# Another order of combination, transposes and gather in the expert pairs of a two-block transformer kernel

### What does this kernel compute?

```python
def hierarchical_moe(h, w_rg, b_rg, w_re, b_re, w_gate, w_up, w_down):
    t = h.reshape(b * s, d)
    ...
    combine = jnp.sum(jax.nn.one_hot(expert_id, N_EXPERTS, dtype=jnp.float32) * w_top[..., None], axis=1).astype(t.dtype)
    hg = jnp.einsum('td,edf->tef', t, w_gate)
    hu = jnp.einsum('td,edf->tef', t, w_up)
    act = jax.nn.silu(hg) * hu * combine[:, :, None]
    y = jnp.einsum('tef,efd->td', act, w_down)
    return y.reshape(b, s, d)
# then: h = h + hierarchical_moe(...), and a last RMS norm
# TOP_K = 2, D_EXPERT = 256, D_MODEL = 1024, N_EXPERTS = 32
```

### What does the change do?

TensorE's program of a pair was: gate and up, gather, transposes, combination of the pair in front, down. It becomes: gate and up, combination of the pair in front, transposes, gather, down. VectorE's copy for the transposes goes ahead of the copy of the gathered rows.

```diff
@@ VectorE
                 if j:
                     y_lo(j - 1)
                 gate(j)
+                act_copy(j)
                 if j + 2 - j % 2 < NT:
                     rows_out(j // 2 + 1, j % 2)
-                act_copy(j)
@@ TensorE
                 gate_up(j)
                 if j == 0:
                     code_rows()
-                if j + 2 - j % 2 < NT:
-                    gather(j // 2 + 1, j % 2)
-                act_transposed(j)
                 if j == 1:
                     residual_in()
                 if j:
                     combine(j - 1)
+                act_transposed(j)
+                if j + 2 - j % 2 < NT:
+                    gather(j // 2 + 1, j % 2)
                 down(j)
```

### What does the profiler show before the change?

How to read it: one execution, slowest core, us unless ns; L and a number is a source line. 1 busy time by engine, 2 the same in 40 slices (tenths; PEclk the granted TensorE clock), 3 DMA queues, 4 the chain that set the end, 5 groups by cost and what they waited for, 6 DMA issues and landing times.

```text
span 1013.7 us, 19307 instructions
## 1 busy us (share of the span) xinstructions
PE 968.4 (96%) x7747; PEld 800.9 (79%) x7748; DVE 569.0 (56%) x1381; ACT 427.8 (42%) x652; POOL 516.9 (51%) x403
## 2 busy tenths in 40 slices
PE   5999999999999999999999998999989999999985
PEld 4878989989989999999978898979977655555542
DVE  7886667676564746764339983331224755554542
ACT  5465345435455765655454544334433211112212
POOL 3657655465986977766677549888642000000000
PEclk9999999999999999999999999999999999999997
DMA  7656442344565644342443235669256999999993
GB/s 286 212 206 246 167 145 106 104 140 173 193 257 195 209 172 160 125 153 100 164 166 114 95 115 177 235 246 360 94 210 256 420 419 420 418 420 418 421 420 145
DMA packets 33060, 230.20 MB, mean 227 GB/s; under 512 B 3792, under 2 KB 3920, under 8 KB 5840
## 3 DMA queue, kind: packets, MB, share of 16 engines
q1 hardware_dynamic: 31248, 220.88, 57.1%
q10 hardware_dynamic: 1728, 8.13, 2.2%
HBM read 275.66 MB, written 3.67 MB: 276 GB/s over the span
## 4 chain that ended last, share of the span: by engine, by line
PE 79%; DVE 9%; DMA 3%; ACT 3%; POOL 3%; issue 2%; ACTq 0%; DVEq 0%; SPq 0%
PE ps L2084 9%; PE ps L2085 9%; PE ps L2086 9%; PE ps L2031 8%; PE ps L2033 8%; PE ps L2032 8%; PE ps L2707 8%; PE ps L2719 4%; PE ps L2646 3%; POOL wlo L582 3%; DMA ring<-in_experts 2%; PE ps L2735 2%; PE ps L2151 1%; ACT whi L609 1%; PE ps L2166 1%
## 5 line engine op out<-in xcount | busy, mean ns | idle before, releaser
L582 POOL TENSOR_TENSOR wlo<-raw,whi 128x512 fp32r<-128x512 f32 (+1 forms) x397 | 515.8, 1333 | 248.9 <-ACT whi L609 248.8
L2084 PE MATMUL ps<-xhi,whi 128*128 128x256 f32 x896 | 260.7, 291 | 6.2 <-POOL wlo L582 4.9
L609 ACT ACTIVATE whi<-raw 128x2048 fp32r<-128x2048 f32 (+4 forms) x112 | 207.6, 1856 | 134.6 <-PE ps L2033 63.2
L2085 PE MATMUL ps<-xhi,wlo 128*128 128x256 f32 x896 | 253.8, 283 | 0.0
L2086 PE MATMUL ps<-xlo,whi 128*128 128x256 f32 x896 | 253.7, 283 | 0.0
L2084 PEld LDWEIGHTS ps<-xhi,whi 128*128 128x128 f32 x896 | 172.1, 192 | 9.1 <-POOL wlo L582 5.6
L2085 PEld LDWEIGHTS ps<-xhi,wlo 128*128 128x128 f32 x896 | 172.2, 192 | 1.3 <-issue 1.0
L2086 PEld LDWEIGHTS ps<-xlo,whi 128*128 128x128 f32 x896 | 172.0, 192 | 0.0
L2031 PE MATMUL ps<-whi,xhi 128*128 128x512 f32 (+3 forms) x330 | 130.5, 396 | 3.1 <-DVE xlo L1102 2.4
L2033 PE MATMUL ps<-whi,xlo 128*128 128x512 f32 (+3 forms) x330 | 125.9, 382 | 0.0
L2032 PE MATMUL ps<-wlo,xhi 128*128 128x512 f32 (+3 forms) x330 | 125.7, 381 | 0.0
(11 more groups left out here) (474 smaller groups left out, 1356.3 us busy)
## 6 DMA issues: line engine op xcount, KB each, us to landing
ring<-in_experts SPq DMA_DIRECT2D x144, 1024.0 KB
raw<-in_weights SPq DMA_DIRECT2D x112, 1024.0 KB, 4.8
x<-in_x SPq DMA_DIRECT2D x2, 512.0 KB, 4.6
mem<-in_mem ACTq DMA_DIRECT2D x2, 512.0 KB, 8.7
mem_parts<-xhi ACTq DMA_DIRECT2D x1, 1024.0 KB, 4.5
mem_parts<-xlo ACTq DMA_DIRECT2D x1, 1024.0 KB, 8.0
xhi<-mem_parts ACTq DMA_DIRECT2D x1, 1024.0 KB, 4.9
xlo<-mem_parts ACTq DMA_DIRECT2D x1, 1024.0 KB, 11.4
```

Source lines behind the costliest of these rows:

```text
L582: ins = pool.tensor_tensor(wlo[:, j, c], raw[:, j, c], whi[:, j, c].bitcast(f32), ALU.subtract)
L609: act.activation(whi[:, n % NSPL, 0:w], raw[:, n % NRAW, 0:w], ACT.Copy).then_inc(hi_ready, 1)
L2084: mm(o_, wh[:, k, cc], hi[:, k0 + r0 + k, :], start=first, stop=False, skip_group_check=True)
L2085: mm(o_, wl[:, k, cc], hi[:, k0 + r0 + k, :], start=False, stop=False, skip_group_check=True)
```

### How fast was the old version?

| | |
|---|---|
| time, median of 3 runs (lowest to highest) | 1019.09 us (1016.79 to 1021.56) |
| time of the profiled execution | 1017.23 us |
| its span | 1013.7 us |
| mean granted clock of TensorE, share of full speed | 0.991 |
| TensorE (PE) busy | 968.4 us, 96% |
| VectorE (DVE) busy | 569.0 us, 56% |
| ScalarE (ACT) busy | 427.8 us, 42% |
| mean DMA rate over the span | 227 GB/s |
| period of one pair in the middle of the expert stage, from one gate product's start to the next (888.04 and 896.19 us) | 8.15 us |

### What happened to the run time?

New time over old: 1.0058, so slower.

| | before | after |
|---|---|---|
| time, median (lowest to highest), 9 runs each, same chip | 1016.63 us (1014.11 to 1021.56) | 1021.13 us (1019.25 to 1024.99) |
| ratio to before, 95% interval | | 1.0058 (1.0037 to 1.0078) |
| time of the profiled execution, its span | 1017.23, 1013.7 us | 1019.25, 1017.1 us |
| mean granted clock of TensorE | 0.991 | 0.990 |
| first gate/up product of pair 0 | 792.49 us | 790.73 us |

The change made the kernel slower by 0.6%. The expert stage happened to begin 1.76 us earlier in the execution profiled after; nothing in front of it was changed. So the two traces are compared from the first product of pair 0 (pairs are counted from 0). Counted from there the end came 5.2 us later, and all of that is there by pair 3.

A forecast was written before the change was run, and what follows sets the result against it. The expert weights' transfers were taken to bound the expert stage. Steady pairs change nothing, slack takes up the first pair's wait, and only the last pair gains, 0.4 us: forecast 1018.7 us, range 1016.3 to 1021.2 us.

The forecast's parts named there:

- The combination also has its operand: Every pair's moved combination: VectorE's low part is made at 899.25, before the products end at about 899.8, so no wait.
- way to slower: In 22 pairs with a gather, TensorE stands 0.3 us: 6.6 us less 2.1 slack, about 1023.6 us; chance 0.04.
- The middle of the stage can slip by about 2 us: Mid expert stage: lateness or gain leaves the end unchanged, as the last pair's first product waits 2.10 us for weights.
- The first pair pays some 1 us of wait: Pair 0: no combination in front covers the gating wait, costing some 1 us, taken up by the last pair's 2.10 us.
- Both still fit: Each steady pair: combination (1.21 us) covers the 0.95 us first wait, gather (1.51 us) covers VectorE's copy; period stays.
- 0.4 us earlier at the last pair: Last pair, without gather: down starts 1.96 us after the last gate product instead of 2.34, if its weights have landed.

### Why was the prediction wrong?

It forecast 0.4 us less (1018.7 us, from a median of 1019.09 over three runs), and the kernel got slower by 0.58% (0.37 to 0.78%), 5.2 us in the profiled executions counted from pair 0. That the measured 1021.13 us still lies inside the forecast range of 1016.3 to 1021.2 us is luck: nine runs put the kernel before at 1016.63 us, 2.5 us under the median that the range was built on.

**The main cause.** In the third pair (pair 2) TensorE stands for 3.21 us before the combination, because VectorE's low part of pair 1's down output, which the combination reads, is not made yet. VectorE keeps its program's order and first makes the list of overflow experts (which experts have over 32 rows), 4.4 us of work that it has in pair 1 alone. Two shifts of the change meet here. In pair 1 the transposes and the gather now come behind the residual's products (3.1 us) and pair 0's combination (1.4 us), and VectorE, which copies both out before it starts its list, starts it that much later against TensorE. And in pair 2 the combination now comes right behind gate and up, not behind gather and transposes as well (1.45 + 0.26 us). TensorE's lateness then delays the next real load of weights, which refills a buffer that pair 3's first products set free, and the weights' stream, until then without a gap, loses 5.3 us. With the list taken out and all else as in the change the kernel took 1015.82 us, 0.9981 of before (0.9960 to 1.0002). With the old order in the first three pairs and the new one in the rest it took 1016.29 us, 0.9985 (0.9965 to 1.0004); with the new order in those three alone it took 1020.86 us, 1.0037 (1.0017 to 1.0056).

**"The combination also has its operand."** This is the step that failed: that the combination, moved ahead of gather and transposes, would find VectorE's low part ready in every pair, so that TensorE would wait for nothing. It was read from a pair in the middle of the stage, where VectorE's low part ends at 899.25 us and the products at 899.8, and taken for all pairs. It holds from pair 3 on. Pair 2 is different: the pair in front of it carries the residual's products on TensorE and the list on VectorE, each once. The forecast's way to slower, worth 4.5 us, had the right event, a combination that comes too early for its operand, but spread it thinly over 22 pairs (0.3 us each) where it sits in one (3.21 us). That its sum came near the measured loss is chance.

**"The middle of the stage can slip by about 2 us."** The forecast took the last pair's wait for its weights as room for lateness anywhere in the stage. That is wrong in its place and its size. The 2.10 us that the last pair waits for its weights are TensorE's slack at the last pair. A slip at pair 3 has another limit: there TensorE sets free the buffer that the next real load needs, and, by an estimate from four traces, only about 1.1 us of lateness cost nothing. TensorE came 6.6 us late to pair 3 (36.98 against 30.35 us after pair 0's start) and made up 1.0 us on the way. About half of that was in pair 22, which like the last has no gather: it had waited 0.96 us before its transposes and now waited 0.47 us before down. Had the transfers kept flowing, the last pair's wait could have taken up 2.1 us of the rest; because its weights came 5.7 us later too, it took up none, and waited 2.09 us once more.

**"The first pair pays some 1 us of wait."** It had no combination to cover the gating. The pair itself came out only 0.2 us longer, and not that way: 1.16 us of products that bring out the slots' codes cover the wait before the transposes, which started at 795.41 us with no idle row in front. Instead the gather now hides the copy, TensorE is through with down earlier, and it waits 1.47 us in one piece for VectorE before the product of the slots' weights, where it had waited 0.81 and 0.52 us with down between. In all four kernels with the new order in pair 0 gate and up of pair 1 then ran 5.35 us, with granted clocks of 0.50 and 0.73 in the windows 802:804 and 804:806 of the change's trace; in both kernels with the old order there it ran 3.66 us at 1.00. That costs TensorE 1.7 us. In the forecast there was no such term. Alone it leaves the time near that of before: two kernels have it without the wait in pair 2. The one with the residual's products and pair 0's combination put behind pair 1's gather took 1018.06 us, 1.0008 of before (0.9990 to 1.0026), and the one without the list 0.9981.

**"Both still fit", period of a pair 8.15 us.** The combination was to cover the gating and the gather the copy. Right: 8.15 us after as before, and the new order in pairs 3 to 23 alone showed no cost (0.9985).

**"0.4 us earlier at the last pair."** Right on TensorE's side: from the first half of gate and up to the end of the span it took 25.1 us in place of 25.6, and down started 1.9 us after the last gate product, as forecast (1.96). In two other kernels (the change without the list, and the one with the residual's products behind the gather) the last pair's gate and up and its filler ran at the full clock. There down waited 1.5 us for its own weights, so that the shorter way could not show; the end was 24.9 us behind the same product.

So the sum of the 6.6 us by which TensorE was late at pair 3: 0.2 in pair 0, 1.7 in pair 1 from the lower clock, 3.2 of wait in pair 2, and 1.5 in the three groups behind it, where the windows read a granted clock of 0.53 and 0.61.

In the change's trace of the expert stage the granted clock falls three times, behind waits of TensorE of 1.47, 3.21 and 2.09 us, and with TensorE busy it reads 1.00 again in the windows from 806, 826 and 998 us on. The Trainium skill, "TensorE: Matmul & The Clock Gate", Part 1, says that the default state is throttled and that activity releases the throttle. The trace agrees: over 1010 to 1016 us, where TensorE has no work, the clock reads 0.50, and behind each of the three falls it came back while TensorE was busy. Not every wait of this length brought it down, as the last section shows.

ScalarE's part of pair 1 was there at 816.32 us, and VectorE still ran its list to the end, until 819.95, before it took the low part up. The Trainium skill, "Perfetto Trace Analysis", Tensor Engine Instruction, says that the execution queues of VectorE and ScalarE are strict FIFO. The trace agrees, for VectorE.

### What carries over to other kernels?

A reordering that is periodic is checked against the pairs that are not: list the work that only one turn has, on every engine, and follow who waits behind it, before any steady pair is priced. An operand that is ready in time in one pair of the trace says nothing of the pair behind a one-time job. Where a ring of buffers feeds a saturated stream, slack is to be read at the refill, not at the last consumer: the question is how late the user that frees the next buffer may be before the queued transfers have all landed, and here that was about 1.1 us (an estimate from the traces of four variants), half of what the last wait for weights suggested.

### What did the runs show of the hardware that was not expected?

After one wait of 1.47 us the granted clock fell to its lower level, in four kernels of four, with the next 64 products taking 5.35 us instead of 3.66. The kernel before had waits of 0.81 and 0.52 us in the same place, with 1.9 us of products between them, and kept the full clock.

The length of the wait alone does not decide it. In front of the last pair's gate and up TensorE waited 2.10, 2.09 and 2.59 us in three kernels (before, the change, the old order in the first three pairs), and the clock read between 0.50 and 0.70 in the next two windows of 2 us. In two others (the change without the list, and with the residual's products behind the gather) it waited 1.96 and 2.08 us at the same place and the clock stayed at 1.00: the same 32 products took 1.93 us there, against 3.29, 2.92 and 3.50 us. Which property decides stays open.
